# Denominator matmuls of two key tiles issued as one run behind the second tile's values

### What is the reference?

```python
SEQ, HEAD_DIM, N_FOX_HEADS, Q_BLOCK = 16384, 64, 8, 128

def forgetting_attention(q, k, v, log_f):
    """FoX: causal softmax attention with logit[t,s] += c[t] - c[s], c = cumsum(log f)."""
    ...
    def block(args):
        qi, ci, i = args
        s = jnp.einsum('bhqd,bhkd->bhqk', qi, k).astype(jnp.float32) * scale
        s = s + ci[..., :, None] - c[..., None, :]
        q_pos = i * Q_BLOCK + jnp.arange(Q_BLOCK)
        s = jnp.where(key_pos[None, :] <= q_pos[:, None], s, -jnp.inf)
        p = jax.nn.softmax(s, axis=-1)
        return jnp.einsum('bhqk,bhkd->bhqd', p.astype(v.dtype), v)
```

### What was edited?

The 4 denominator matmuls of a key tile leave `pv` for a function of their own. In the slots, an even key tile's denominators are no longer issued behind its values. They are issued one key tile later, behind the values of the odd tile, and the odd tile's own follow at once. The count and the operands of the matmuls stay the same. `s_pv` still rises once for each key tile, so it rises for the even one a step later, and the wait on VectorE's gather of the denominators moves with them. On the diagonal chunks (`s >= NS`) the order stays as it was.

```diff
+            def denominators(b):
+                G, kt = b // 8, b % 8
+                s, p = G // 4, G % 4
+                if kt == 0 and G >= 1:
+                    e.wait_ge(s_acc, 3 * G)
+                for n in [n for n in range(last_unit[b] - 1, last_unit[b] + 1) if n >= 0 and BLOCK[n] == b]:
+                    half = UNITS[n][3]
+                    c0 = max(0, 128 * kt - 512 * half) if s >= NS else 0
+                    for h in range(2):
+                        lhs = WREP[s % 2][:, 2 * p + h, kt, :] if s < NS else ONESB[:, 0:32]
+                        row = 64 * half + 32 * h
+                        ins = e.matmul(DEN_ps[row:row + 32, c0:512], lhs, PR[n % NRING][:, 512 * h + c0:512 * h + 512],
+                                       start=(kt == 0), stop=(kt == 7), skip_group_check=True)
+                ins.then_inc(s_pv, 1)
+
             def pv(b):
...
-                if kt == 0 and G >= 1:
-                    e.wait_ge(s_acc, 3 * G)
-                for n in units:
-                    half = UNITS[n][3]
-                    c0 = max(0, 128 * kt - 512 * half) if s >= NS else 0
-                    for h in range(2):
-                        lhs = WREP[s % 2][:, 2 * p + h, kt, :] if s < NS else ONESB[:, 0:32]
-                        row = 64 * half + 32 * h
-                        ins = e.matmul(DEN_ps[row:row + 32, c0:512], lhs, PR[n % NRING][:, 512 * h + c0:512 * h + 512],
-                                       start=(kt == 0), stop=(kt == 7), skip_group_check=True)
-                ins.then_inc(s_pv, 1)
+
+                if s >= NS:
+                    denominators(b)
+                elif kt % 2 == 1:
+                    denominators(b - 1)
+                    denominators(b)
```

### What did one profiled run look like?

How to read it: one execution, slowest core, us unless ns; L and a number is a source line. 1 busy time by engine, 2 the same in 40 slices (tenths; PEclk the granted TensorE clock), 3 DMA queues, 4 the chain that set the end, 5 groups by cost and what they waited for, 6 DMA issues and landing times.

```text
span 2710.2 us, 46390 instructions; the slowest of 8 cores (2686.5 to 2710.2 us)
## 1 busy us (share of the span) xinstructions
PE 2444.8 (90%) x16094; PEld 967.0 (36%) x16094; DVE 1088.7 (40%) x1533; ACT 1664.3 (61%) x2032; POOL 292.5 (11%) x328
## 2 busy tenths in 40 slices
PE   3979987787999999999999999998886799999997
PEld 1334445542233333333333333322332344444443
DVE  3564026662455555544333333222213443433421
ACT  2323346645788888888888888899773352424311
POOL 3332000030001111011110000000001201011011
PEclk8989987798999999999999999999996899999999
DMA  7964444437356543565534653113002136344454
GB/s 222 290 228 167 128 128 125 113 67 105 72 102 117 102 83 69 100 117 102 96 71 84 118 106 78 40 38 103 3 1 101 55 110 186 100 140 152 136 183 128
DMA packets 201599, 302.65 MB, mean 112 GB/s; under 512 B 58272, under 2 KB 109216, under 8 KB 201248
## 3 DMA queue, kind: packets, MB, share of 16 engines
q1 hardware_dynamic: 112944, 218.02, 25.9%
q0 software_dynamic: 70000, 61.74, 16.3%
q10 hardware_dynamic: 18432, 19.93, 2.1%
HBM read 324.68 MB, written 49.81 MB: 138 GB/s over the span
## 4 chain that ended last, share of the span: by engine, by line
PE 74%; DMA 8%; ACT 6%; issue 5%; DVE 4%; POOL 1%; SPq 1%; ACTq 0%; DVEq 0%; POOLq 0%
PE psall L1059 10%; PE psall L1099 9%; PE psall L1739 9%; PE psall L1036 8%; PE psall L1040 8%; PE psall L1110 6%; PE psall L1632 5%; PE psall L501 4%; DMA XN<-xns 3%; PE psall L498 2%; PE psall L1684 2%; PE psall L781 2%; DMA DQ<-w_a 2%; PE psall L755 1%; ACT P L1230 1%
## 5 line engine op out<-in xcount | busy, mean ns | idle before, releaser
L1230 ACT ACTIVATE P<-psall,RS 128x1024 bf16<-128x1024 f32 x960 | 1060.8, 1114 | 185.9 <-PE psall L1059 149.6
L1739 PE MATMUL psall<-HTf,WC 128*128 128x512 bf16 x1408 | 319.7, 383 | 1.5 <-ACT HTf L1809 1.3
L1099 PE MATMUL psall<-P,VW 128*64 128x512 bf16 x1920 | 299.2, 392 | 0.0
L1036 PE MATMUL psall<-XB,WKV 128*128 128x512 bf16 x960 | 252.5, 388 | 28.2 <-DVE VW L1333 16.8
L1040 PE MATMUL psall<-WKV,XB 128*128 128x512 bf16 x960 | 248.7, 384 | 7.3 <-DVE KT L1326 5.6
L1059 PE MATMUL psall<-QAB,KT 64*128 64x512 bf16 x1024 | 199.7, 386 | 11.5 <-ACT P L1230 11.5
L1333 DVE TENSOR_TENSOR VW<-psall,VS 128x512 bf16<-128x512 f32 x120 | 83.0, 691 | 301.4 <-PE psall L1040 301.4
L1739 PEld LDWEIGHTS psall<-HTf,WC 128*128 128x128 bf16 x1408 | 136.7, 99 | 168.7 <-issue 13.5
L1110 PE MATMUL psall<-P,WREP 128*32 128x512 bf16 x1920 | 192.0, 390 | 0.0
L1059 PE MATMUL psall<-QSEL,KT 64*128 64x512 bf16 x896 | 175.8, 389 | 1.9 <-ACT P L1230 1.8
L1326 DVE CAST KT<-psall 128x512 bf16<-128x512 f32 x120 | 82.9, 691 | 190.7 <-PE psall L1036 190.7
(11 more groups left out here) (197 smaller groups left out, 2836.2 us busy)
## 6 DMA issues: line engine op xcount, KB each, us to landing
XN<-xns SPq DMA_DIRECT2D x104, 512.0 KB, 4.7
XB<-xTs POOLq DMA_DIRECT2D x15, 2048.0 KB, 21.6
XT<-xT SPq DMA_DIRECT2D x12, 2048.0 KB, 14.0
WC<-Wg_b SPq DMA_DIRECT2D x88, 256.0 KB, 2.6
WC<-Wu_b SPq DMA_DIRECT2D x88, 256.0 KB, 2.7
WC<-Wd_b SPq DMA_DIRECT2D x88, 256.0 KB, 2.7
DV_s<-ESV ACTq DMA_DIRECT2D x48, 192.0 KB, 5.8
XNE<-xns SPq DMA_DIRECT2D x16, 512.0 KB, 6.8
```

The lines of the kernel that those rows point to most:

```text
L1036: ins = e.matmul(ps, WKV[:, kc, 128 * p:128 * (p + 1)], X_[:, kc, 512 * half:512 * half + 512], start=(kc == 0), stop=(kc == 7))
L1099: e.matmul(O_ps[half][64 * h:64 * h + 64, c0:512], V[:, 128 * p + 64 * h:128 * p + 64 * h + 64], PR[n % NRING][:, 512 * h + c0:512 * h + 5 ...
L1230: e.activation(out=PR[n % NRING], in_=S2, func=AF.Exp, scale=RS[s % 2][:, kt:kt + 1]).then_inc(s_exp, 1)
L1739: ins = e.matmul(ps, WC[c % NWC][:, 128 * kc:128 * (kc + 1)], HT3[tb % 2][:, kc, :], start=(kc == 0), stop=(kc == 7))
```

### How fast was the old version?

| | |
|---|---|
| time, median of 3 runs | 2712.61 us (2708.25 to 2802.55) |
| the profiled execution's own time | 2711.86 us |
| its span on the slowest core, core 4 | 2710.2 us (cores 2686.5 to 2710.2 us) |
| TensorE (PE) busy on that core | 2444.8 us, 90% of the span |
| ScalarE (ACT) busy | 1664.3 us, 61% |
| VectorE (DVE) busy | 1088.7 us, 40% |
| GpSimd (POOL) busy | 292.5 us, 11% |
| engines on the chain of waits that ended last | PE 74%, DMA 8%, ACT 6%, issue 5%, DVE 4% |
| from 700 to 1600 us | PE busy 98.47 to 99.20 of every 100 us, ACT 83.36 to 86.52, granted clock 0.98 to 1.00 |

### Did it help?

Change in run time: -0.69%.

The change makes the kernel 0.7% faster: the ratio to the kernel before is 0.9931, with a 95% interval of 0.9913 to 0.9949. On 2712.6 us that is a gain of 18.7 us (13.8 to 23.6). The median over all 20 executions is 2697.41 us (2684.77 to 2979.5), before the change 2714.77 (2704.84 to 2957.77). In some executions of either kernel the cores of one die ran at a lower granted clock and the time was up to 11% longer, so the ratios and the comparisons of times here are of the other executions. The profiled execution took 2692.23 us, and its slowest core, core 5, has a span of 2690.7 us.

A forecast was written before the change was run, and what follows sets the result against it. TensorE, busy 99 of every 100 us, was taken to bound the slots. 240 pairs at 0.10 to 0.11 us gave 24 to 26 us, less 1 or 2 for small losses: 2688 us, range 2677 to 2704.

The forecast's parts named there:

- That TensorE sets the pace in the slots: In the slots: TensorE is busy 99 of every 100 us, and ScalarE's idle time mostly ends on scores of L1059.
- The size of the gain: Whole kernel: 24 to 26 us on TensorE's path before small losses, ending at 2688 us, 0.9% faster.
- small losses: 1 or 2 us taken off for late evacuations and for ScalarE's extra work at slot starts.
- the count: In the slots: 1920 denominator matmuls make 240 pairs of key tiles, each saving 0.10 to 0.11 us.
- the predicted price: On TensorE in the slots: each change of shape costs about 0.10 us, second denominators 0.23 us instead of 0.33.
- That uneven steps would not hold ScalarE back: Slots: steps of 0.88 and 1.43 us even out within four units; otherwise 0.15 us waits per pair end at 2724 us.
- That the later release of P buffers and of VectorE's gather of the denominators would bring no wait: In the slots: P buffers come free a step later, but the seventh unit's scores come only after that, so no wait.

### Why was the prediction right in kind, and a third too high in size?

**The main cause.** The change gains because TensorE changes the shape of its matmuls once less for every pair of key tiles, and each such change costs 0.11 to 0.13 us on the engine that sets the pace. Five orders of the same matmuls show it, with 4 to 7 shape changes in four units (a unit is one key tile of one head pair and 512 queries, a slot is a pass over 1024 keys with 64 units, and V/2 is the values of one query half):

| order of a pair of key tiles (S scores, V values, D denominators) | shape changes | us for four units | a slot, us, mean of 12 slots and 8 cores |
|---|---|---|---|
| S VV S DD | 4 | 4.75 | 80.0 |
| S V S V DD (the change) | 5 | 4.88 | 82.0 |
| S V D S V D (before) | 6 | 4.99 | 83.5 |
| S V S D V D (late, not joined) | 6 | 4.99 | 83.6 |
| S V S V/2 D V/2 D | 7 | 5.12 | 85.7 |

Every step of one change of shape moves four units by 0.11 to 0.13 us. The two orders with the same count agree to 0.2 us in a slot, although one has the denominators a step later.

**What the profile says of the rest of the price.** In the timeline before, values take 0.56 us and denominators 0.33, and the joined pair of denominators 0.55 after the change. One more set in the run of the same shape costs 0.22 us, a set on its own 0.33. The matmuls and their columns are the same in all orders. The Trainium skill's page "TensorEngine Tiling (Array Packing)", in the section Tiling Modes, says that changing the tiling mode, and not only the tile, drains TensorE. By that rule, a run of one tiling pays once at its end, and the trace agrees; the price, which that page does not give, is 0.11 to 0.13 us here. That it is a drain inside the engine is the word of the Trainium skill; the runs show only that the time goes with the count of changes. A rival stands untested: the weights of a new shape are loaded only as its run starts, as these rows of core 5 after the change show (PEld is TensorE's weight load).

```profile
1005.62 0.14 PEld L1114 LDWEIGHTS psall<-P,VW 128*64 128x64 bf16 x4 [0.23 <-issue]
...
1006.18 0.12 PEld L1091 LDWEIGHTS psall<-P,WREP 128*32 128x32 bf16 x8 [0.41 <-issue]
```

The matmuls of these two runs start at 1005.62 and 1006.18 too. All 8 weight loads of the joined denominators lie in the first 0.12 us of their run, so the second set's load costs no time of its own. A load of 0.12 to 0.14 us that nothing covers, once for every run, would cost about the same as a drain, and no run tells the two apart.

**That TensorE sets the pace in the slots: right.** The prediction read it from TensorE's 99% busy time and from ScalarE's waits for scores, and every one of the orders moved the slots as it moved TensorE's four units.

**The size of the gain: about a third too high.** The prediction counted 24 to 26 us, took off 1 or 2 for small losses, and came to 2688 us; the kernel gained 18.7 us (13.8 to 23.6), and a median of 2697.41 us lies in its range of 2677 to 2704. The step that was too large is the count: it let all 240 pairs of key tiles pay 0.10 to 0.11 us. In the 12 slots between the third and the fifteenth gate matmuls (each slot has one set of them), 192 pairs gained 18.35 us in the mean of the cores, 0.096 us each. The 48 pairs ahead of these slots and behind them gained 1.2 us together, about a quarter of their share. The stretches of the profiled executions that hold no pair came out 1.6 us longer, much less than the cores differ by there (before the change, 567 to 584 us from the start to the first gate matmuls).

**Even in the 12 slots not every pair pays.** These are scores (L1059) that start 12 pairs apart in one slot of core 3, before and then after the change:

```profile
1065.74 0.39 PE L1059 MATMUL psall<-QSEL,KT 64*128 64x512 bf16 x2
...
1125.66 0.39 PE L1059 MATMUL psall<-QSEL,KT 64*128 64x512 bf16 x2
```

```profile
1054.06 0.39 PE L1059 MATMUL psall<-QSEL,KT 64*128 64x512 bf16 x2
...
1112.60 0.39 PE L1059 MATMUL psall<-QSEL,KT 64*128 64x512 bf16 x2
...
1116.30 0.94 PE L1030 MATMUL psall<-WKV,XB 128*128 128x8 bf16 x32 [0.18 <-issue]
```

The 12 pairs go from 59.92 to 58.54 us, 0.115 us each, a little over the predicted price. The whole slot gains 1.59 us, so its other four pairs gain only 0.2 together. At the slot's end the gate matmuls now follow values and not denominators, and TensorE stands idle ahead of them for 0.18 us ("issue" is a wait whose cause the profile does not show). On core 3 such waits take 2.5 us over the 12 slots, where the kernel before has none. At 0.115 us each, 192 pairs would gain 22 us; they gained 18.35, so an estimate of 3 to 4 us went in these slots alone, where the prediction took off 1 or 2 for all of its small losses.

**Where the rest went, in the last slot.** Behind its first eight key tiles no projection is left, so TensorE has time to spare and ScalarE sets the pace. ScalarE's rows on core 3 before the change, in its last slot (ECT is extra work for the diagonal chunks):

```profile
1809.51 4.13 ACT L1230 ACTIVATE P<-psall,RS 128x1024 bf16<-128x1024 f32 x4
1813.59 0.60 ACT L1206 ACTIVATE ECT<-psall 128x512 f32<-128x512 f32 x1
...
1855.96 4.12 ACT L1230 ACTIVATE P<-psall,RS 128x1024 bf16<-128x1024 f32 x4
```

And after the change, with two rows of TensorE:

```profile
1784.48 4.34 ACT L1240 ACTIVATE P<-psall,RS 128x1024 bf16<-128x1024 f32 x4
...
1808.26 4.34 ACT L1240 ACTIVATE P<-psall,RS 128x1024 bf16<-128x1024 f32 x4
...
1810.40 0.61 PE L1091 MATMUL psall<-P,WREP 128*32 128x512 bf16 x8
1810.94 0.39 PE L1059 MATMUL psall<-QAB,KT 64*128 64x512 bf16 x2
...
1831.87 4.34 ACT L1240 ACTIVATE P<-psall,RS 128x1024 bf16<-128x1024 f32 x4
```

Four exponentials take 4.12 to 4.13 us back to back before. After the change they take 4.34, since the fourth waits for its scores, which TensorE starts at 1810.94, behind the joined denominators. The period goes from 4.65 to 4.74 us, in the mean of ten (1809.51 to 1855.96, 1784.48 to 1831.87). So the long step, values and two sets of denominators in one, holds back the scores behind it, and where ScalarE has no slack that costs time. With the joining in the first and last slot alone, the stretch behind the last gate matmuls took 151.64 to 151.70 us, against 151.30 to 151.34 on seven of eight cores before. So this slot loses 0.3 us where a gain of 1.6 was counted.

**Where the rest went, in the first slot: not settled.** Between the second and the third gate matmuls every core stops for a load, in one long wait or in two. This is the timeline of core 0 before the change:

```profile
642.82 0.39 PE L1059 MATMUL psall<-QSEL,KT 64*128 64x512 bf16 x2
654.96 1.22 DVE L1263 SCALAR_TENSOR_TENSOR XN<-XN 128x1024 f32<-128x1024 f32 x1 [18.61 <-DMA XN<-xns]
...
657.33 1.48 PE L1036 MATMUL psall<-XB,WKV 128*128 128x512 bf16 x3 [14.11 <-DVE VW L1333]
```

VectorE waits 18.61 us for x rows, so it can't evacuate a projection, and TensorE stands still for 14.11 us. If the load's landing sets the end of the wait, a gain ahead of it can only bring TensorE to the wait sooner. In the mean of the cores the time outside such long waits falls in this stretch from 86.8 us to 85.2 with the change, and to 83.0 with the values joined too, about as much as in the other slots. The long waits grow from 16.8 to 17.9 and 19.5 us. That fits, but the order with seven changes of shape does not: the time outside the waits rises to 88.9 us, and the waits, which should have become shorter, are 18.5 us. They scatter from 13 to 23 us from core to core, and joining in the first and last slot alone did not settle it either. The prediction had no such wait in its sum, although the kernel before has one of 16.2 us on its slowest core.

**That uneven steps would not hold ScalarE back: right in 12 slots, wrong in the last.** The prediction set the step with values alone (0.88 us) against exponentials of 1.114 us and expected it to even out within four units, and it does so where projections follow: on core 3 the scores wait for exponentials for 0.6 us in the 12 slots together. ScalarE's exponentials can also follow each other more closely than their length: two take 2.12 us, so one starts 1.01 us after the other.

```profile
1004.98 2.12 ACT L1240 ACTIVATE P<-psall,RS 128x1024 bf16<-128x1024 f32 x2 [0.18 <-PE psall L1059]
1007.27 1.11 ACT L1240 ACTIVATE P<-psall,RS 128x1024 bf16<-128x1024 f32 x1 [0.17 <-PE psall L1059]
```

These are ScalarE's rows of core 5 after the change. Every group still begins with a wait for TensorE's scores, the sign of an engine that is not the limit.

**That the later release of P buffers and of VectorE's gather of the denominators would bring no wait: borne out.** With the denominators late but not joined, these waits are moved nearly as in the change, and four units took the 4.99 us of before.

### What carries over to other kernels?

Where TensorE sets the pace, count how often its order goes from one tile shape to another, and put runs of the same shape together: here each change cost 0.11 to 0.13 us, half or a little more of the 0.22 us that 512 more columns cost. Read the price from the distance between the starts of groups, since a group's busy time, which fell by 44.4 us for a gain of 18.7, reaches into the group behind it. Multiply it only by the places in which that engine sets the pace: in the last slot, where ScalarE is full, joining lost 0.3 us.

### What did the runs show of the hardware that was not expected?

In these orders the price hardly depends on which shapes meet. Going from 6 changes of shape to 5, from 5 to 4 and from 6 to 7 exchanges other pairs of shapes each time, and moved four units by 0.11, 0.13 and 0.13 us, all at a granted clock of 1.00 in the stretches read (2.4 GHz).

Exponentials of 1.11 us each start 1.01 us apart when their scores are ready, so a sum of lengths overstates what ScalarE needs. The Trainium skill's page "ScalarE: Activation LUTs", in the section What ACT_TABLE_LOAD costs, states an overlap of about 93 ns for such instructions back to back, and the trace agrees with 0.10 us.
